# Modulation sums by accumulating transfers instead of VectorE multiply-adds

### What is the reference?

```python
mod = (jax.nn.silu(c) @ w_ada + b_ada)           # (2048) @ (2048, 12288)
shift1, scale1, gate1, shift2, scale2, gate2 = jnp.split(mod, 6)
h = rms_norm(x, norm1_w) * (1.0 + scale1) + shift1
aq, ak, av, gq, gf, gi, gg = jnp.split(h @ w_in, split_at)   # 7 x 1024 columns
...                                              # dilated attention, gated recurrence
x = x + gate1 * (mix @ w_out)
h2 = rms_norm(x, norm2_w) * (1.0 + scale2) + shift2
x = x + gate2 * (square(relu(h2 @ w_ff1)) @ w_ff2)
...                                              # second block, no modulation
```

### Which lines change?

The pieces come in another order: slot s now loads piece 2s and 2s + 1, the left and the right 1024 columns of the same 128 rows, and four runs of 32 pieces fill two accumulators in turn. ScalarE multiplies the piece in place in the ring by its column of silu(c). GpSimd then issues a transfer from the ring to the accumulator of that half: a plain one for k = 0, one with `accum_op=add` for the others, each waiting for the one before it on the same accumulator. A piece's load waits until the accumulating transfer of the piece four before has landed. VectorE keeps the transpose and the reduction, now four times for four blocks of 512 columns, in the second slot of the next run.

```diff
--- before.py
+++ after.py
@@ -76,14 +76,14 @@
 WO_ORDER = [(b, k) for b in range(3) for k in (0, 1, 2)] + [(b, 3) for b in range(3)] + [(3, k) for k in range(4)]
 
 
-def ada_quarters(slot):
-
-    return [slot] if slot < ADA_SLOTS else []
-
-
-def ada_collected(slot):
-
-    return [slot // 4 - 1, slot // 4] if slot % 8 == 7 else []
+def ada_pieces(slot):
+
+    return [(q, q // 32, q % 32 // 2, q % 2) for q in (2 * slot, 2 * slot + 1)] if slot < ADA_SLOTS else []
+
+
+def ada_runs_done(slot):
+
+    return [slot // KT - 1] if slot >= KT and slot % KT == 1 else []
 
 
 WIDE, NARROW, TAIL = (6, 7, 4, 5, 2, 3), (6, 7), (2, 3, 7, 4, 5)
@@ -171,7 +171,9 @@
         ada_used, ada_sum, arg_rdy = sem("ada_used"), sem("ada_sum"), sem("arg_rdy")
         ring_in = [sem(f"ring_in{j}") for j in range(CH)]
         parts_rdy = sem("parts_rdy")
-        ring_used, sel_rdy, mod_mm, mod_rdy = (sem(n) for n in ("ring_used", "sel_rdy", "mod_mm", "mod_rdy"))
+        prod_rdy, acc_free = sem("prod_rdy"), sem("acc_free")
+        acc_add = [sem(f"acc_add{i}") for i in range(2)]
+        sel_rdy, mod_mm, mod_rdy = (sem(n) for n in ("sel_rdy", "mod_mm", "mod_rdy"))
         sum_rdy, rstd_rdy = sem("sum_rdy"), sem("rstd_rdy")
         y_rdy, x_block, row_rdy = sem("y_rdy"), sem("x_block"), sem("row_rdy")
         a_tr, a_aff, a_hi, a_lo = sem("a_tr"), sem("a_aff"), sem("a_hi"), sem("a_lo")
@@ -359,19 +361,18 @@
 
             sp.wait_ge(y_rdy, 4)
 
-            def ada_load(quarter):
-                for q in (2 * quarter, 2 * quarter + 1):
-                    if q >= CH:
-                        sp.wait_ge(ring_used, q - CH + 1)
-                    sp.dma_start(ada_ring[:, q % CH, :], ada_b[:, q % KT, D // NC_ + q // KT, :]).then_inc(ring_in[q % CH], 16)
+            def ada_load(q, run, k, half):
+                if q >= CH:
+                    sp.wait_ge(acc_add[half], 16 * (q // 2 - 1))
+                sp.dma_start(ada_ring[:, q % CH, :], ada_b[:, k, D // NC_ + 2 * run + half, :]).then_inc(ring_in[q % CH], 16)
 
             w_in = a["w_in"].rearrange("a (j k p) n -> p (a j) k n", j=CH, p=P)
             for B, c0 in enumerate(proj_columns()):
                 for j in range(CH):
                     load(B, j, w_in[:, j, :, c0:c0 + NC_])
                     if B:
-                        for quarter in ada_quarters(CH * (B - 1) + j):
-                            ada_load(quarter)
+                        for piece in ada_pieces(CH * (B - 1) + j):
+                            ada_load(*piece)
 
             def mlp(M, w1, w2):
                 v1 = w1.rearrange("a (j k p) (u n) -> p (a j) k u n", j=CH, p=P, n=NC_)
@@ -397,13 +398,14 @@
                     B, j = B0 + pos // CH, pos % CH
                     load(B, j, v[:, k, :, b, :])
                     if ada and B <= OUT0 + 1:
-                        for quarter in ada_quarters(CH * (B - 1) + j):
-                            ada_load(quarter)
+                        for piece in ada_pieces(CH * (B - 1) + j):
+                            ada_load(*piece)
                     if ada and pos == 2 * CH - 1:
                         for slot in range(CH * (OUT0 + 1), ADA_SLOTS):
-                            for quarter in ada_quarters(slot):
-                                ada_load(quarter)
-                        sp.wait_ge(ring_used, 8 * ADA_BLOCKS)
+                            for piece in ada_pieces(slot):
+                                ada_load(*piece)
+                        for half in range(2):
+                            sp.wait_ge(acc_add[half], 16 * 4 * KT)
                         sp.dma_start(X[:, :, :], a["x"].rearrange("a (t p) d -> p (a t) d", p=P)).then_inc(x_in, 16)
 
             def mlp(M, w1, w2):
@@ -490,6 +492,18 @@
                 pool.wait_ge(sum_rdy, i + 1)
                 pool.tensor_tensor(rstd[:, :], ssq[:, :], mhalf[:, :], ALU.pow).then_inc(rstd_rdy, 1)
 
+            def ada_add(q, run, k, half):
+
+                pool.wait_ge(prod_rdy, q + 1)
+                total = ada_acc[:, half, :, :].rearrange("p c n -> p (c n)")
+                if k:
+                    pool.wait_ge(acc_add[half], 16 * (KT * run + k))
+                    pool.dma_start(total, ada_ring[:, q % CH, :], accum_op=ALU.add).then_inc(acc_add[half], 16)
+                else:
+                    if run:
+                        pool.wait_ge(acc_free, run)
+                    pool.dma_start(total, ada_ring[:, q % CH, :]).then_inc(acc_add[half], 16)
+
             power(0)
             done = 1
             groups = proj_groups()
@@ -498,6 +512,11 @@
                     if (i and groups[i - 1][0] == "hg" and s == 11) or (kind == "at" and s in (4, 8)):
                         power(done)
                         done += 1
+                    for piece in ada_pieces(CH * B0 + s):
+                        ada_add(*piece)
+            for slot in range(CH * OUT0, ADA_SLOTS):
+                for piece in ada_pieces(slot):
+                    ada_add(*piece)
             power(done)
             power(done + 1)
             pool.wait_ge(a_tr, 3 * KT // 2)
@@ -524,6 +543,12 @@
             act.wait_ge(dve_const, 3)
             act.activation(sin[:, :, :], ang, ACT.Sin).then_inc(act_const, 1)
             act.activation(cos[:, :, :], ang, ACT.Sin, scale=0.5).then_inc(act_const, 1)
+
+            def ada_products(q, run, k, half):
+
+                act.wait_ge(ring_in[q % CH], 16 * (q // CH + 1))
+                piece = ada_ring[:, q % CH, :]
+                act.activation(piece, piece, ACT.Copy, scale=sc[:, k:k + 1]).then_inc(prod_rdy, 1)
 
             def hg_own(g, B0, s):
                 if s == 4:
@@ -637,6 +662,8 @@
                         hg_stage(pi, pB, s) if pk == "hg" else at_stage(pi, pB, s, False)
                     (hg_own if kind == "hg" else at_own)(idx, B0, s)
                     split_hi(act, B0 + s // CH + 1, s % CH)
+                    for piece in ada_pieces(CH * B0 + s):
+                        ada_products(*piece)
 
             def tail(n, B0, stick, turn, steps, B, splits):
 
@@ -646,6 +673,9 @@
                     at_stage(n, B0, s, stick)
                     if 0 <= s - 3 < splits:
                         split_hi(act, B + 1 + (s - 3) // CH, (s - 3) % CH)
+                    if turn == 1:
+                        for piece in ada_pieces(CH * OUT0 + s - 2):
+                            ada_products(*piece)
 
             tail(AT_GROUPS - 1, OUT0 - 3, False, 1, EARLY1, OUT0, CH)
 
@@ -873,28 +903,17 @@
             modulation(SHIFT1, GATE1)
             scale(g1, SCALE1, "norm1")
 
-            def ada_collect(n):
-
+            def ada_collect(run):
+
+                for n in range(4):
+                    if n % 2 == 0:
+                        dve.wait_ge(acc_add[n // 2], 16 * KT * (run + 1))
+                    d()
+                    dve.transpose(rtf, ada_acc[:, n // 2, n % 2, :])
+                    d()
+                    ins = dve.tensor_reduce(ada_part[:, 4 * run + n, :], rtf.rearrange("p (b c) -> p b c", c=32), AX_X, ALU.add)
+                ins.then_inc(parts_rdy if run == 3 else acc_free, 1)
                 d()
-                dve.transpose(rtf, ada_acc[:, n // 2 % 2, n % 2, :])
-                d()
-                ins = dve.tensor_reduce(ada_part[:, n, :], rtf.rearrange("p (b c) -> p b c", c=32), AX_X, ALU.add)
-                if n == ADA_BLOCKS - 1:
-                    ins.then_inc(parts_rdy, 1)
-                d()
-
-            def ada_sums(quarter):
-
-                for q in (2 * quarter, 2 * quarter + 1):
-                    k, acc = q % KT, ada_acc[:, q // KT % 2, :, :].rearrange("p c n -> p (c n)")
-                    dve.wait_ge(ring_in[q % CH], 16 * (q // CH + 1))
-                    if k == 0:
-                        ins = dve.tensor_scalar(acc, ada_ring[:, q % CH, :], sc[:, k:k + 1], None, ALU.mult)
-                    else:
-                        dve.wait_ge(ring_used, q)
-                        ins = dve.scalar_tensor_tensor(out=acc, in0=ada_ring[:, q % CH, :], scalar=sc[:, k:k + 1],
-                                                       in1=acc, op0=ALU.mult, op1=ALU.add)
-                    ins.then_inc(ring_used, 1)
 
             def selector(Z):
 
@@ -908,10 +927,8 @@
                 ins.then_inc(sel_rdy, 1)
 
             def ada_slot(slot):
-                for quarter in ada_quarters(slot):
-                    ada_sums(quarter)
-                for done in ada_collected(slot):
-                    ada_collect(done)
+                for run in ada_runs_done(slot):
+                    ada_collect(run)
 
             def wide(tile):
                 return tile.rearrange("p t (h d) -> p (t h) d", d=HD)
```

### Where does the old version spend its time?

The page is one execution under the profiler, slowest core; times in us unless marked ns, Lnnn a source line. Parts: engine busy times, 40 slices in busy tenths (PEclk is TensorE's granted clock), DMA queues, the critical chain, the costliest instruction groups (busy, mean ns, idle before and its releaser), DMA issues.

```text
span 2593.6 us, 27785 instructions
## 1 busy us (share of the span) xinstructions
PE 2361.1 (91%) x10794; PEld 1959.0 (76%) x10794; DVE 1674.8 (65%) x1420; ACT 991.0 (38%) x745; POOL 62.1 (2%) x63
## 2 busy tenths in 40 slices
PE   0498988776899999999999899998999999999999
PEld 0487776565688888888888688887788888888887
DVE  7899898877655555556555855565665555555564
ACT  1143222333343333333343355565343434333432
POOL 0000000000000000000000200000000000000000
PEclk9999998887999999999999999999999999999999
DMA  7898785766545555555555454453455555555553
GB/s 316 330 360 321 248 290 199 251 215 210 165 153 188 194 184 189 193 186 186 194 190 167 139 185 163 146 168 122 152 190 194 192 182 192 188 186 192 191 182 112
DMA packets 232897, 519.13 MB, mean 200 GB/s; under 512 B 9657, under 2 KB 10114, under 8 KB 228226
## 3 DMA queue, kind: packets, MB, share of 16 engines
q1 hardware_dynamic: 232834, 518.27, 59.0%
HBM read 516.14 MB, written 2.10 MB: 200 GB/s over the span
## 4 chain that ended last, share of the span: by engine, by line
PE 74%; DVE 13%; issue 6%; ACT 2%; DMA 2%; DVEq 1%; POOL 1%; POOLq 0%; ACTq 0%; SPq 0%
PE PS L216 23%; PE PS L218 23%; PE PS L217 23%; DVE ada_acc L895 4%; ACT w_hi L202 2%; DVE MS L854 1%; PE PS L1337 1%; DMA ada_raw<-in_w_ada_dram 1%; DVE w_lo L206 1%; DVE GN L292 1%; DMA raw<-in_w_in_dram 1%; POOL rstd L491 1%; PE PS L1370 1%; DVE rt L879 0%; DVE ada_part L881 0%
## 5 line engine op out<-in xcount | busy, mean ns | idle before, releaser
L206 DVE TENSOR_TENSOR w_lo<-raw,w_hi 128x2048 fp32r<-128x2048 f32 x392 | 899.0, 2295 | 788.3 <-ACT w_hi L202 785.6
L202 ACT ACTIVATE w_hi<-raw 128x2048 fp32r<-128x2048 f32 x392 | 749.9, 1915 | 1202.4 <-PE PS L218 1140.6
L216 PE MATMUL PS<-w_hi,A_hi 128*128 128x512 f32 x2112 | 840.1, 398 | 24.4 <-DVE A_lo L300 16.8
L217 PE MATMUL PS<-w_lo,A_hi 128*128 128x512 f32 x2112 | 828.8, 392 | 0.0
L218 PE MATMUL PS<-w_hi,A_lo 128*128 128x512 f32 x2112 | 828.6, 392 | 0.0
L216 PEld LDWEIGHTS PS<-w_hi,A_hi 128*128 128x128 f32 x2112 | 402.2, 190 | 109.1 <-DVE A_lo L300 17.2
L218 PEld LDWEIGHTS PS<-w_hi,A_lo 128*128 128x128 f32 x2112 | 400.5, 190 | 85.0
L217 PEld LDWEIGHTS PS<-w_lo,A_hi 128*128 128x128 f32 x2112 | 401.4, 190 | 81.3 <-issue 0.5
L216 PE MATMUL PS<-w_hi,H_hi 128*128 128x512 f32 x1024 | 402.9, 393 | 0.1
L218 PE MATMUL PS<-w_hi,H_lo 128*128 128x512 f32 x1024 | 399.4, 390 | 0.0
L217 PE MATMUL PS<-w_lo,H_hi 128*128 128x512 f32 x1024 | 398.9, 390 | 0.0
(11 more groups left out here) (248 smaller groups left out, 1143.8 us busy)
## 6 DMA issues: line engine op xcount, KB each, us to landing
raw<-in_w_ff_dram SPq DMA_DIRECT2D x128, 1024.0 KB, 5.1
X<-in_w_ada_dram SPq DMA_DIRECT2D x128, 512.0 KB, 5.6
raw<-in_mlp_w_in_dram SPq DMA_DIRECT2D x64, 1024.0 KB, 5.4
raw<-in_mlp_w_out_dram SPq DMA_DIRECT2D x64, 1024.0 KB, 4.9
raw<-in_w_in_dram SPq DMA_DIRECT2D x56, 1024.0 KB, 8.1
raw<-in_sb_w_qkv_dram SPq DMA_DIRECT2D x48, 1024.0 KB, 5.1
ada_raw<-in_w_ada_dram SPq DMA_DIRECT2D x32, 1024.0 KB, 7.2
raw<-in_w_out_dram SPq DMA_DIRECT2D x16, 1024.0 KB, 8.4
```

The source lines that it names most:

```text
L202: act.activation(w_hi[:, j, :, :], raw[:, j, :, :], ACT.Copy).then_inc(hi_rdy, 1)
L206: dve.tensor_tensor(w_lo[:, j, :, :], raw[:, j, :, :], w_hi[:, j, :, :].bitcast(F32), ALU.subtract).then_inc(lo_rdy, 1)
L216: pe.matmul(bank(pair + t), h, w_hi[:, j, k, :], start=first, stop=False)
L217: pe.matmul(bank(pair + t), h, w_lo[:, j, k, :], start=False, stop=False)
```

### What were the times without the change?

| | |
|---|---|
| time, median of 3 | 2598.69 us (2595.94 to 2598.8) |
| profiled execution, its own time | 2595.39 us |
| its span | 2593.6 us |
| PE busy | 2361.1 us (91%) |
| DVE (VectorE) busy | 1674.8 us (65%) |
| ACT (ScalarE) busy | 991.0 us (38%) |
| POOL (GpSimd) busy | 62.1 us (2%) |
| DMA queue q1 | 518.27 MB, 59.0% of 16 engines |

### What happened to the run time?

Change in run time: +6.9%.

The changed kernel takes 2776.93 us (2770.91 to 2779.27) against 2597.77 us, both the median of four executions: ratio 1.0685, 95% interval 1.0672 to 1.0699, so 179 us or 6.9% more. The span of the profiled execution is 2774.1 us against 2593.6.

A forecast was written before the change was run, and what follows sets the result against it. The prediction took transfer traffic and the longer buffer cycle to bound the slots with pieces: 10 us instead of 7.55, 64 x 2.45 = 157 us more, the rest unchanged. It gave 2750 us, range 2620 to 2920.

The forecast's parts named there:

- The added traffic: Slots with modulation pieces: the change adds 1 MB from buffer to accumulator, beside a 1 MB weight chunk and two 0.5 MB pieces.
- counted once: Added traffic without the accumulator's read: 3.15 MB a slot at 363 GB/s need 8.7 us, over the 7.55 us slot.
- counted twice: Added traffic with the addition also reading the accumulator: 4.2 MB a slot need 11.5 us, over the 7.55 us slot.
- A slot was put at 10 us: Stretch with the pieces: 10 us taken per slot instead of 7.55, so 64 x 2.45 = 157 us more.
- The buffer's cycle is longer too: Piece buffers: load 5.5 us, scaling 1 to 3, addition at least 5.5, then the next load; 6.5 to 10 us per slot.
- ScalarE has room for the scalings: Stretch with the pieces: 128 scalings at 1.06 us add 135 us to ScalarE's 146 of 483 us, which fits.
- VectorE's relief: Stretch with the pieces: VectorE loses 160 us of work, returning at most 50 to 75 us through TensorE's idle time and clock.
- The rival: Buffer-to-buffer additions hardly load the engines carrying HBM reads; some 50 us go, to about 2550 us; chance of faster 0.13.

### Why was the prediction right, and where its terms were off?

The prediction was 2750 us, range 2620 to 2920, slower with chance 0.84; the kernel took 2776.93 us. The main cause of the 179 us is the one it named, the transfer engines' time: half a megabyte added to the accumulators by a transfer takes 2.65 us of all 16 engines, and the 128 transfers into the accumulators take 329 us beside 337 us for the HBM loads of the stretch that carries the pieces. The two fill it: 669 us at a busy share of 1.00, where there had been 486 us at 0.74.

- The added traffic, 1 MB in each of the 64 slots (a slot is the time for one weight chunk and two pieces): the prediction priced it counted once, 8.7 us a slot, and counted twice, 11.5 us. With the additions turned into plain copies the kernel took 2646.23 us and a slot 8.72 us. That this meets 8.7 is in part luck, as the engines were 94% busy there. An addition takes 2.65 us of the engines where a copy takes 1.30, so "twice" holds for the engine time. The Trainium skill, DMA: Bandwidth & Descriptors, section Rules for kernel authors, states that an accumulating transfer reads its destination and writes it later; the factor of 2.04 fits that, though the runs here do not show the read itself.
- That the additions' bytes are what costs: with each addition cut to an eighth of its columns, and number, issue and waits kept, the kernel took 2616.06 us, so 161 us went.
- A slot was put at 10 us, 64 x 2.45 = 157 us more. It was too small: the slot was 10.64 us, and the stretch grew by 183 us. The sum gave some 2755 us and was put as 2750; the time lies 27 us over the point. The bound for counting twice, 11.5 us, was too large: it took 4.2 MB at the 363 GB/s at which the HBM loads had run. In the terms measured since, 2 x 2.65 + 4 x 1.41 = 10.9 us, and the 125 MB of HBM loads are 3.7 half megabytes a slot and not 4, which gives 10.6. The 10 us itself was a choice between 8.7 and 11.5 and no sum, so that it came this near is in part luck.
- Part of this was not in the sum at all: three times, when a run of 32 pieces is done, GpSimd must not overwrite the accumulators before VectorE has collected them, and VectorE comes to that behind a weight subtraction that itself waits for a late chunk. For 9 to 10 us the transfer engines are busy only 17 to 25%. With the collection moved ahead in its slot the kernel took 2758.34 us, 19 us less.
- "The buffer's cycle is longer too", load, scaling, addition, load: a real wait, 578 us of it on SyncE, but a small cause. Its links as the prediction listed them, 5.5, 1 to 3 and 5.5 us, make 12 to 14 us for two slots, so 6 to 7 us a slot; for the 10 us at the top of its range there is only the remark that the weight loads queue behind the piece's load, without a price. In the changed kernel load and addition took 9.3 and 8.5 us because the engines were crowded. With the additions taken from another tile, so that a piece's buffer was free after its scaling, the stretch ended 32 us earlier and the kernel took 2764.11 us. The loads, issued sooner, took 17.6 us to land instead of 9.3. A wait as long as this in the list was mostly the crowding of the engines seen from the issuing side.
- ScalarE has room for the scalings: right. 128 scalings took 146.1 us, 1.15 us each and not 1.06. With ScalarE scaling and VectorE adding, and no transfers, the kernel took 2589.82 us, 7 us less than before.
- VectorE's relief was to return at most 50 to 75 us: it returned nothing that can be seen, as VectorE waited 331 us for ScalarE, and ScalarE for transfers. VectorE was 86% busy in the stretch before, but it was not what the changed kernel waited for.
- The rival, that additions within the on-chip memory hardly load the engines that read HBM, is refuted: without the loads of the pieces the kernel took 2643.17 us and the additions landed in 7.5 us instead of 8.5, and with the additions the loads of the pieces landed in 9.3 us instead of 5.5. The Trainium skill, DMA: Bandwidth & Descriptors, section Issuing engines are not separate DMA queues, says the same: transfers started by ScalarE, SyncE or GpSimd run on the same 16 engines and interleave. The trace agrees: the shares of the queue that SyncE fills and of the one that GpSimd fills add up to 0.995 of the 16 engines.
- A rival that the prediction did not name, that the two chains of additions, each waiting for the one before, set the slot by themselves, is refuted: in the run without loads of pieces, in 12 us with no HBM load in flight, additions landed in 5.0 us and two of them took 5.6 us, with the engines 100% busy.

TensorE's side of it: it was idle for 232 of 669 us instead of 79 of 486, and its granted clock was 0.82 of 2.4 GHz on average instead of 0.92; in two of the three gaps, where it did nothing, it stood at 0.50, that is 1.2 GHz. Its busy time for the same matmuls grew from 407 to 437 us. Whether that cost time of its own was not tested.

What stays open: how the 179 us divide exactly between full engines, cycle and gaps. Copying instead of adding took away 131 us, taking the addition out of the buffer's cycle 32 us, and moving the collection ahead 19 us, but each was taken alone, and they overlap.

### What carries over to other kernels?

Before moving element-wise work into transfers, add up the transfer engines' time in that stretch, not in the whole span: here the average over the whole span was 59%, the stretch had 74%, and its first 61 us 97%. Count a transfer that adds as two of its size (2.65 against 1.30 us for 0.5 MB). And where a list of waits names a transfer as what ended them, take the transfer out of the cycle in an experiment before the order of waits is blamed.

### What did the runs show of the hardware that was not expected?

- An addition by transfer costs 2.04 times the engine time of a copy of the same bytes within the on-chip memory; the copy (1.30 us for 0.52 MB) costs about what a load from HBM does (1.41 us).
- Additions alone fill the 16 engines: with nothing else to carry they moved 188 GB/s at a busy share of 1.00, where the HBM loads had run at 363 GB/s at 0.97.
- Short rows cost more than their share of the bytes: additions of 512 bytes a partition took 0.54 us of the engines, where an eighth of 2.65 is 0.33; loads of 512 bytes a partition took about 0.65 us, an estimate that puts half a megabyte of weights in the same stretch at 1.50 us, as in the run without loads of pieces.
- Moving tiles changed the speed of TensorE. With two padding tiles replaced by the 4 KB spare, the matmuls of `w_lo` in the MLP stages took 397 ns on average instead of 390, and each of the two MLP stages 648.6 instead of 639.1 us, at a granted clock of 1.00 in both. The rows, with the spare and then of the kernel after (busy us, mean ns | idle):

```profile
L218 PE MATMUL PS<-w_lo,H_hi 128*128 128x512 f32 x1024 | 406.3, 397 | 0.0
```

```profile
L219 PE MATMUL PS<-w_lo,H_hi 128*128 128x512 f32 x1024 | 398.9, 390 | 0.0
```

Which of the moved tiles does it was not tried. An experiment that adds a buffer should have a look at a stage that it does not touch.
